# A decoder layer in three passes: positions taken in strips of every eighth, a conv over 16 phases, and late weights prepared in DRAM

**Profiler page.** One profiled execution on the slowest core, in us unless ns is written; L12 is line 12 of the kernel. 1 busy time (PEld: TensorE's weight loads), 2 busy tenths in 40 slices (PEclk: granted clock), 3 DMA queues, 4 the chain that ended last, 5 costly groups with the idle time before them and its releaser, 6 DMA issues.

```text
span 1529.5 us, 20241 instructions; the slowest of 8 cores (1490.7 to 1529.5 us)
## 1 busy us (share of the span) xinstructions
PE 1404.7 (92%) x6674; PEld 639.7 (42%) x6674; DVE 787.1 (51%) x1307; ACT 470.5 (31%) x793; POOL 195.5 (13%) x198
## 2 busy tenths in 40 slices
PE   3588999999999999999999999926999999999997
PEld 0344455544444444444444444402444444444443
DVE  2246655527455363737263544426455656756744
ACT  0222333324232423233242323104223333333331
POOL 2011110013020020202020202020000000000000
PEclk9889999999999999999999999957888999999999
DMA  9999999361221303040303006975262374343331
GB/s 289 154 183 175 196 174 233 71 164 69 71 68 39 99 27 112 1 138 1 96 15 95 17 28 131 148 177 165 68 167 70 111 179 124 110 133 116 111 115 78
DMA packets 169044, 172.74 MB, mean 113 GB/s; under 512 B 103760, under 2 KB 145008, under 8 KB 163696
## 3 DMA queue, kind: packets, MB, share of 16 engines
q1 hardware_dynamic: 143536, 149.41, 35.0%
q0 software_dynamic: 25408, 22.05, 11.8%
HBM read 142.05 MB, written 50.36 MB: 126 GB/s over the span
## 4 chain that ended last, share of the span: by engine, by line
PE 79%; DVE 7%; DMA 6%; SPq 4%; issue 3%; ACT 0%; POOL 0%; DVEq 0%; ACTq 0%; POOLq 0%
PE ps L290 56%; PE ps L296 15%; PE ps L412 5%; SPq L1098 4%; DMA sb_W<-w_in 3%; PE ps L305 2%; DMA sb_W<-w_ada 2%; DVE sb_t L841 1%; DMA sb_xs<-w_o 1%; DVE sb_t L796 1%; PE ps L376 1%; DVE sb_us L937 1%; PE ps L422 1%; DVE sb_xs L801 0%; DVE sb_us L836 0%
## 5 line engine op out<-in xcount | busy, mean ns | idle before, releaser
L290 PE MATMUL ps<-sb_hT,sb_W 128*128 128x512 bf16 x3064 | 711.3, 383 | 12.3 <-DMA sb_W<-w_in 7.1
L290 PEld LDWEIGHTS ps<-sb_hT,sb_W 128*128 128x128 bf16 x3064 | 299.2, 99 | 361.6 <-issue 39.7
L964 POOL TENSOR_TENSOR sb_rstd<-sb_tmp,sb_neghalf 128x1 f32<-128x1 f32 x96 | 72.3, 753 | 936.4 <-DVE sb_tmp L890 484.8
L290 PE MATMUL ps<-sb_us,sb_W 128*128 128x512 bf16 x512 | 118.9, 383 | 37.3 <-DVE sb_ms L871 27.3
L290 PE MATMUL ps<-sb_aT,sb_W 128*128 128x512 bf16 x512 | 131.4, 409 | 13.5 <-ACT sb_Cb L564 8.3
L974 POOL TENSOR_TENSOR sb_W<-sb_cst,sb_xs 128x640 bf16<-128x640 f32 x64 | 90.9, 1444 | 307.5 <-PE ps L412 260.6
L290 PE MATMUL ps<-sb_W 128*128 128x512 bf16 x512 | 125.8, 396 | 3.6 <-DVE sb_W L922 3.6
L296 PE MATMUL ps<-sb_W,sb_hT 128*128 128x512 bf16 x512 | 114.3, 379 | 0.0
L767 DVE TENSOR_SCALAR sb_aT<-ps,sb_cols 128x512 bf16<-128x512 f32 x64 | 48.0, 750 | 128.2 <-PE ps L412 128.2
L868 DVE SCALAR_TENSOR_TENSOR sb_ms<-ps,sb_sg 128x512 bf16<-128x512 f32 x56 | 38.7, 691 | 105.0 <-PE ps L290 105.0
L290 PEld LDWEIGHTS ps<-sb_us,sb_W 128*128 128x128 bf16 x512 | 49.8, 98 | 100.5 <-issue 42.7
(11 more groups left out here) (121 smaller groups left out, 1347.4 us busy)
## 6 DMA issues: line engine op xcount, KB each, us to landing
sb_W<-w_in POOLq DMA_DIRECT2D x12, 1024.0 KB, 26.6
sb_hT<-hT_d SPq DMA_DIRECT2D x12, 1024.0 KB, 9.1
sb_xs<-x SPq DMA_DIRECT2D x16, 512.0 KB, 10.6
sb_W<-w_ada SPq DMA_DIRECT2D x8, 1024.0 KB, 20.5
hT_d<-sb_hT SPq DMA_DIRECT2D x8, 1024.0 KB, 6.9
sb_W<-a_d SPq DMA_DIRECT2D x8, 1024.0 KB, 11.9
y_d<-sb_aT SPq DMA_DIRECT2D x16, 512.0 KB, 2.9
mb_d<-sb_ms SPq DMA_DIRECT2D x16, 512.0 KB, 4.1
```

The source lines that it names most:

```text
L290: last = pe.matmul(bank[:, :], w[:, kc, lc * 128:(lc + 1) * 128], src[:, kc, :], start=(kc == 0), stop=(kc == 7))
L964: pool.tensor_tensor(out=rstd1[k][:, :], in0=tmp1[k][:, :], in1=neghalf[:, 0:1], op=ALU.pow).then_inc(p_pow, 1)
```

**Old kernel.**

| | us |
|---|---|
| median of the runs (2) | 1526.58 |
| the profiled execution | 1531.28 |
| its span on the slowest core (7) | 1529.5 |
| spans of the 8 cores | 1490.7 to 1529.5 |
| PE busy on core 7 | 1404.7 (92%) |
| DVE, ACT, GpSimd busy | 787.1, 470.5, 195.5 |
| first matmul of the first pass, core 7 | 55.8 |
| `zb(0)` starts, core 7 | about 329 |
| last job of the second pass that ran without a gap | ends about 992 |

**Computes.**

```python
def reference(x, c, ...):            # x (8, 4096, 1024) f32, one layer
    shift, scale, gate = split(c @ w_ada + b_ada, 3)
    h = rmsnorm(x, g_pre) * (1 + scale) + shift
    p = h @ w_in                     # 1024 -> 8 * 1024: val, glu, zA, u, v, zB, gA, gB
    a = val * sigmoid(glu)
    y = depthwise_causal_conv(a, conv_w, width=31) + conv_b
    y = silu(layernorm_over_channels(y)) * silu(zA)
    yA = y @ w_conv_out
    v = layernorm(gelu(v))
    s = tril(W_s) @ v + b            # per head (8), inside chunks of 128 positions
    yB = (gelu(u) * s * silu(zB)) @ w_sgu_out
    merged = sigmoid(gA) * yA + sigmoid(gB) * yB
    x = x + gate * (merged @ w_o)
    return rmsnorm(x, g_final)
```

**Modification.**

**Strips.** A tile of the first and last pass is now every eighth position (8m+i for tile i, 512 rows of x with a stride of 8 rows). The second pass keeps 512 neighbouring positions, whose columns are ordered in 8 pieces of 64. So the tensors that pass between them are written or read in pieces: `hT_back` is 8 DMAs of 128 partitions x 8 pieces x 64 elements (128 bytes), `mb_store` 8 DMAs of the same shape. `a_write` (2 per tile) and `y_load` (1 per tile) become rows of 1024 bytes. W_s, its mask and bias are permuted on the host. The `v` jobs take their stationary operand from `hv`, two buffers that DVE fills with `chunk_copy`, one copy per chunk.

**Conv over 16 phases.** A conv job covers two groups of 8 channels by 16 phases: 6 matmuls of 256 columns instead of 5 of 512. DVE evacuates in two halves, `taps` writes 768 elements instead of 640 (from bf16), with a ring of 5 instead of 6.

**Late weights.** GpSimd casts the six late slots from DRAM to DRAM (wl_d) in stages 1 to 3; w_o is scaled by `wo_step`, 16 small DVE instructions spread over stages 5 and 6, each behind the store of the one before. SP reads them all back in stage 7. Mean and rstd are transposed on PE (`mt`) and stored as 32 rows of 128.

**First two tiles.** The order is first half of tile 0 (all `gg`, then all `gv`), transposes of tile 1, first half of tile 1, second half of tile 0, second half of tile 1. The four slots arrive whole. `x_load(1)` is issued right behind w_ada. The `gb` jobs run 4 ahead of `yb` instead of 3, the `o` jobs one place later.

```diff
-NP = 8
...
+NP = 16
...
-NQ = 5
+NQ = 3
+NTAP = 2 * NQ * 128
...
+UNITS = [(0, 0), (1, 0), (0, 1), (1, 1)] + [(i, h) for i in range(2, NT) for h in range(2)]
...
+    jobs += [("gg", 0, j) for j in range(4)] + [("gv", 0, j) for j in range(4)] + [("tr", 1, kc) for kc in range(8)]
...
-        jobs += [("gb", i, 0), ("s", i, 6), ("gb", i, 1), ("s", i, 7), ("gb", i, 2)]
+        jobs += [("mt",)] if i == NT - 1 else []
+        jobs += [("gb", i, 0), ("s", i, 6), ("gb", i, 1), ("s", i, 7), ("gb", i, 2), ("gb", i, 3)]
         for j in range(8):
-            jobs += [("gb", i, j + 3)] if j + 3 < 8 else []
+            jobs += [("gb", i, j + 4)] if j + 4 < 8 else []
...
+            def v_job(i, c, half):
+                if half == 0:
+                    pe.wait_ge(d_hv, 4 * i + c + 1)
+                bank = begin("v", i, c, half)
+                for kc in range(8):
...
+            def first_half():
+                arrived(0, 0)
+                stepwise(0)
+                for j in range(1, 4):
+                    channels(begin("gg", 0, j), slot(0), j, hT[0])
+                arrived(0, 1)
+                for j in range(4):
+                    channels(begin("gv", 0, j), slot(1), j, hT[0])
+                for kc in range(8):
+                    transpose(1, kc)
...
-                w = wkr[:, (g % NSLOT) * 640:(g % NSLOT) * 640 + 640]
-                for q in range(NQ):
-                    last = pe.matmul(bank[:, :], w[:, q * 128:(q + 1) * 128], zum[b % 2][:, g % 8, 4 - q:4 - q + T],
-                                     start=(q == 0), stop=(q == NQ - 1))
+                w = wkr[:, (g % NSLOT) * NTAP:(g % NSLOT + 1) * NTAP]
+                for h in range(2):
+                    for q in range(NQ):
+                        k = h * NQ + q
+                        last = pe.matmul(bank[:, h * MP:(h + 1) * MP], w[:, k * 128:(k + 1) * 128],
+                                         zum[b % 2][:, 2 * (g % 8) + h, 2 - q:2 - q + MP],
+                                         start=(q == 0), stop=(q == NQ - 1))
...
+            def wo_step(k):
+                kc, half = k // 2, k % 2
+                dve.wait_ge(l_wof[half], 16 * (kc + 1))
+                if k > 0:
+                    dve.wait_ge(l_wos, 16 * k)
+                sl = slice(half * 512, (half + 1) * 512)
+                dve.scalar_tensor_tensor(out=wos[:, :], in0=grow[:, sl], scalar=0.5, in1=gateb[:, sl],
+                                         op0=ALU.mult, op1=ALU.mult).then_inc(d_wos, 1)
...
-                                  scalar2=None, op0=ALU.add).then_inc(d_y, 1)
+                for h in range(2):
+                    sl = slice(h * MP, (h + 1) * MP)
+                    last = dve.tensor_scalar(out=yr[:, g % 8, sl], in0=bank[:, sl],
+                                             scalar1=cols[:, 64 + 2 * g + h:65 + 2 * g + h],
+                                             scalar2=None, op0=ALU.add)
+                last.then_inc(d_y, 1)
...
+            def chunk_copy(i, c):
+                if c == 0:
+                    dve.wait_ge(l_hr[i % 2], 128 * (i // 2 + 1))
+                elif c >= 2:
+                    dve.wait_ge(pe_job, at[("v", i, c - 2, 1)] + 1)
+                src = hT[i % 2].rearrange("q k (p m) -> q k p m", p=NS)[:, :, :, c * 16:(c + 1) * 16]
...
                     for n in range(8):
                         conv_out(8 * i + n)
+                        if n in (2, 4):
+                            chunk_copy(i, n // 2 - 1)
+                        if n in (1, 4, 7):
+                            wo_at(i, ("zb", n))
...
-            pool.wait_ge(l_ada[5], 16)
-            for k in range(2):
-                for h in range(2):
-                    arrive_half(2 * k, h)
-                    arrive_half(2 * k + 1, h)
+            pool.wait_ge(l_ada[4], 16)
...
-                    first = (4, 8, 6, 10, 12)[q - 1]
+                if q in (3, 5, 6):
+                    first = {3: 4, 5: 8, 6: 6}[q]
+                    pool.wait_ge(pe_job, at[("ada", 0)] + 1)
                     arrive(first, first + 1)
+            pool.wait_ge(pe_job, at[("tr", NT - 2, 7)] + 1)
+            pool.dma_start(out=cwp, in_=cwp_d).then_inc(l_cwp, 16)
+            arrive(10, 11, 12, 13)
             pool.wait_ge(l_cwp, 16)
             pool.wait_ge(pe_job, at[("gv", NT - 1, 7)] + 1)
             for g in range(NSLOT):
                 if i == 0:
...
-                    for kind in LAST:
-                        pool.dma_start(out=slot(LAST[kind]), in_=column_block(kind)).then_inc(l_cw[kind], 16)
                 for c in range(4):
...
+            def mb_store(i, j):
+                sp.wait_ge(d_mb, 8 * i + j + 1)
+                sp.dma_start(out=pieces(mb_d, j, i), in_=msA[:, j, :].rearrange("q (p m) -> q p m", p=NS)
+                             ).then_inc(l_mbw, 16)
...
-                sp.dma_start(out=hTt[i % 2].ap(), in_=hT_d[i]).then_inc(l_hr[i % 2], 16)
+                for kc in range(8):
...
+            def wo_turn(i, n):
+                if i in (5, 6):
+                    k = 8 * (i - 5) + n
+                    sp.wait_ge(d_wos, k + 1)
+                    sp.dma_start(out=wl_d[6 + k % 2, :, k // 2, :], in_=wos[:, :]).then_inc(l_wos, 16)
+                    if k + 2 < 16:
+                        wo_row(k + 2)
...
+            def y_load(i):
+                if i >= 2:
+                    sp.wait_ge(d_sub, 8 * (i - 2) + 8)
+                sp.dma_start(out=yraw[i % 2], in_=y_d[:, 2 * i:2 * i + 2, :].rearrange("(j q) p m -> q j (p m)", q=128)
+                             ).then_inc(l_y[i % 2], 16)
...
-            sp.wait_ge(l_wh[1][0], 16)
             x_load(1)
...
+            sp.wait_ge(l_wt[1], 16)
+            hT_store(0)
+            a_write(0, 0)
...
+                    sp.wait_ge(pe_job, at[("zb", NT - 1, 7)] + 1)
+                    sp.wait_ge(pe_stat, NG // 4)
+                    sp.wait_ge(l_pc, 16 * len(LAST))
...
+                    last_piece(("win", 4))
+                    last_piece(("win", 5))
                     sp.wait_ge(l_yw, 32 * NT)
...
                     hT_load(0)
+                    last_piece(("win", 12))
+                    last_piece(("win", 13))
...
-                    for kc in range(3, 8):
-                        wo_row(kc)
-                mb_store(i, 0)
+                    y_load(1)
+                    last_piece(("wco", 0))
+                    last_piece(("wco", 1))
+                    sp.wait_ge(d_mr, 1)
+                    sp.dma_start(out=mean_d.rearrange("(k m) -> k m", m=128), in_=mrow[0:32, :]).then_inc(l_mw, 16)
+                    sp.dma_start(out=rstd_d.rearrange("(k m) -> k m", m=128), in_=mrow[32:64, :]).then_inc(l_mw, 16)
+                    sp.wait_ge(l_wos, 16 * 16)
+                    sp.dma_start(out=wo[0], in_=wl_d[6]).then_inc(l_wo[0], 16)
+                    sp.wait_ge(d_vn, 4 * NT)
+                    sp.dma_start(out=wo[1], in_=wl_d[7]).then_inc(l_wo[1], 16)
+                    sp.dma_start(out=gfin, in_=gfin_d).then_inc(l_gfin, 16)
+                    sp.wait_ge(l_mw, 32)
+                    sp.wait_ge(p_wk, NG)
+                    m_load(0)
+                    m_load(1)
```

More of the change, by code:

```diff
@@ L156, in build_nc @@
     t32a = [t32t[:, 0, :], t32t[:, 1, :]]
+    hv = [t32t[:, k, :].bitcast(BF16).rearrange("p (k t) -> p k t", k=8) for k in range(2)]
     sg = [sgt[:, k, :] for k in range(4)]
@@ L240, in build_nc @@
     l_m = [sem("l_m%d" % k) for k in range(2)]
-    l_m01 = [sem("l_m01_%d" % k) for k in range(2)]
     l_mb = sem("l_mb")
@@ L270, in build_nc @@
     stat_buf = lambda key: {"x": 6, "v": 0, "o": 2}[key[0]] + key[2] % {"x": 4, "v": 2, "o": 4}[key[0]]
-    sg_groups = [("gg", i) for i in range(NT)]
+    sg_groups = [("gg", NT - 1)]
     for _i in range(NT):
@@ L298, in tokens @@
                 last.then_inc(pe_job, 1)
+            def v_job(i, c, half):
[3 more added lines that the diff above has]
+                for kc in range(8):
+                    last = pe.matmul(bank[:, :], hv[c % 2][:, kc, :], slot(8 + half)[:, kc, :],
+                                     start=(kc == 0), stop=(kc == 7))
+                last.then_inc(pe_job, 1)
             def transpose(i, kc):
@@ L449, in _ @@
                 transpose(0, kc)
-            for i in range(NT):
-                glu(i)
+            first_half()
+            for unit in UNITS[1:]:
+                glu(*unit)
             for i in range(NT):
@@ L708, in gate_part, with wo_at @@
                     ins.then_inc(d_gp, 1)
[L710 to L724 removed]
+            def wo_step(k):
[6 more added lines that the diff above has]
+                                         op0=ALU.mult, op1=ALU.mult).then_inc(d_wos, 1)
+            def wo_at(i, place):
+                if i in (5, 6):
+                    wo_step(8 * (i - 5) + WO_PLACES.index(place))
+            row_steps = {}
+            for q in range(2, NT):
+                if q == 2:
```

(56 more changed lines are left out.)

463 lines of the change are left out of this document (220 added, 243 removed).

**Forecast.** TensorE was taken to bound the second pass. Terms without the seam sum to -17; with the seam core 7 gives 1437 and core 3 1449, the slowest deciding: 1448 us, range 1418 to 1486.

**Effect.** New time over old: 0.967, so faster.

The change takes 1479.8 us (median of 11 runs), the kernel before 1529.2 in the same session (10 runs). The ratio is 0.967, 95% interval 0.962 to 0.972: faster. Medians here are of all runs, while ratios leave out those that a lower granted clock on part of the chip made longer (one die over 1% longer than the other, or the run over 1.5% above the fastest of its kernel), so kernels are compared by their ratios. The time lies inside the forecast range (1418 to 1486), 32 us above the number forecast (1448). The profiled run of the change took 1482.1 us.

A forecast was written before the change was run, and what follows sets the result against it.

The forecast's parts named there:

- Conv, -27.6: Second pass: six matmuls of 256 columns take 0.65 us, 0.43 less per job, over 64 conv jobs: -27.6 us.
- DVE between v and yb, -6: Second pass: 0.6 us more wait before s, none before yb, 0.9 less in 7 stages: -6 us (-10 to +5).
- wo_step in DVE's chain, +5: Stages 5 and 6: four wo_step of 0.685 us stand in DVE's chain, 2.5 us each stage: +5 us.
- First pass, -15: First two tiles: feeding two half tiles from two slots leaves less of the 28 us lost: -15 us (-28 to 0).
- Entry, +9 (0 to 20): Into the second pass: zb(0) waits 4 us for hT_back(0), plus 5 for late weight casts: +9 us.
- Stores of w_o in stages 5 and 6, +18: First wo_step store queues behind 17 us of pieces on SP; PE waits 9 us per stage: +18 us (0 to 24).
- Seam and last pass, -44 on core 3 and -76 on core 7: Between second and last pass: wo_part, casts and small y DMAs go, 4 us of loss left; last-pass tile stays 56 us.
- Cheap pieces: Rival: 13 ns per piece holds for reads; no stall in stages 5 and 6, half at entry; 1426 us, chance 0.2.
- Doubled pieces: Rival: 1 MB pitch doubles piece price, hT_back takes 36 us, three places wait 19 us more each; 1505 us, chance 0.06.
- The clock stays low after a shorter stall: Rival: 9 us gaps of stages 5 and 6 lower one die's clock, 25 us come back; 1474 us, chance 0.13.
- Mean and rstd: Rival at the seam: m_load(0) lands 15 us later, norm(0, 0) blocks DVE, PE stops; 1467 us, chance 0.1.
- Pieces pace the second pass: Rival: pieces at 78 ns make second-pass stages 94 us, total past 1557 us; chance 0.04.

The follow-up runs named there:

- contiguous reads: The change with hT_back reading each tile in one piece per partition row (1 KB rows) instead of eight 128-byte pieces; 1465.9 us, one run that counts.
- stores first: The change with hT_back(i+1) and a_load(i+1) of stages 5 and 6 issued behind the first two stores of prepared w_o; 1487.4 us, ratio 0.977.

**Why the prediction came out as it did.**

- *Conv, -27.6: right.* Six matmuls of 256 columns are 0.66 us from start to start:

```profile
669.05 0.82 PE L460 MATMUL ps<-sb_W 128*128 128x256 bf16 x6
669.71 1.89 PE L309 MATMUL ps<-sb_hT,sb_W 128*128 128x512 bf16 x8
```

- *DVE between v and yb, -6: right.* No wait before `yb` is left in stages 0 to 4 and 7, and 5.9 us in seven before `s`. Together with conv this makes the intervals 1-2 and 2-3 78.1 and 78.3 where 78 to 79 was forecast. The chain was not free of idle time as I wrote: the earlier trace rows has DVE wait 0.80 us for POOL before a `vn`. That wait stands in both kernels and changes nothing in the difference.
- *wo_step in DVE's chain, +5: right.* Where the stores are in time (contiguous reads; stores first on most cores) the intervals 5-6 and 6-7 are 80.9 us instead of 78.1, 5.6 together. The two waits of 0.7 us before `yb` belong here.
- *First pass, -15: right in sum.* On core 3 it ends at 325.2 us. Before, the first `vn` came at 364.6, which puts its `zb` jobs at 341.5 (23.1 earlier, as on core 7): 16 less. But not by my split: the start came 5 us later on average and 10 on core 3, not 3 (first `gg` at 54.9 to 63.5 us against 49.9 to 59.2), and less was lost behind it.
- *Entry, +9 (0 to 20): the step that failed.* It is 27.5 us on core 3, 12.0 to 27.5 over the cores. One of my signs of being wrong came with it: the first `zb` job starts after 345 us on five cores (352.7 on core 3). I counted `hT_back(0)` from its issue behind `a_write(7, 0)` and gave the casts 5 us. I did not see that the strips make it wait for the store of tile 7, and took neither the store (28.5 us on core 3, 5.4 without the casts) nor the issue (21.8, 9.8 without them) at its length beside casts. So the path was wrong and not only the size.
- *The fourth interval, a step that was left out of the sum: +11 to +17 (90.8 to 96.7 against 79.8).* I followed SP's queue in stages 5 and 6 behind the pieces and not in stage 4, where b_gate_bc stands behind the same eight DMAs.
- *Stores of w_o in stages 5 and 6, +18: the mechanism right, the size too large.* DVE waits 9.3 us for the store in stage 5:

```profile
767.49 8.42 SPq L1141 DMA_DIRECT2D sb_hT<-hT_d  x8
776.09 2.18 SPq L1170 DMA_DIRECT2D sb_W<-a_d  x1
778.36 4.00 SPq L1160 DMA_DIRECT2D wl_d<-sb_wos  x1
...
786.89 0.69 DVE L774 SCALAR_TENSOR_TENSOR sb_wos<-sb_xs,sb_gateb 128x512 bf16<-128x512 f32 x1 [9.28 <-DMA wl_d<-sb_wos]
```

but the pieces took SP 8.4 us there, with no cast in flight, and not 17, so the intervals 4-5 and 5-6 are only 4.0 and 5.6 us above their floors of 78.1 and 80.9 on core 3: 9.6.
- *Seam and last pass, -44 on core 3 and -76 on core 7: right within 4 us, in part by luck.* It was 40.1 and 72.6. That the tile of the last pass stays at 56.0 was wrong by 0.8, a gain of 5.6 in seven tiles, so the seam itself gave some 35 of the 44. That PE waits for w_o there was the last link only: the casts cost most of it. On core 7, 32 us of the 72.6 are what that core took longer than core 3 in the kernel before. I put this down to a clock that fell because PE stood still, and that cause is not shown (see the rivals). The forecast time rests on core 3 and does not use it.

The forecast for core 3 was 1449, its span is 1480.3, 31 us more: 18.5 at the entry, 16.9 in the fourth interval, 3.9 at the seam, less 8.4 in the stages with w_o (9.6 for 18), sum 30.9. That the measured time lies in the forecast range is luck in part: the range was made wide by other rivals, two losses that I had too small or not at all came to 35 us, and a term that was too large gave 8 back.

The rivals. *Cheap pieces* was near on the price (it had 7 us for a tile's reads): eight DMAs of pieces keep SP for 7 to 10 us when no cast is in flight. It was wrong that cheap pieces mean a short wait; they are cheap or dear by their neighbours. *Doubled pieces* fell for the same reason. The Trainium skill, DMA: Bandwidth & Descriptors, under Latency and other measured facts, has a row pitch of 4 MB slow a copy to half of its rate at 512 KB. No run here varies the pitch, so none shows such a loss or its absence at 1 MB; a price doubled by it did not come. *The clock stays low after a shorter stall* fell at the longest stall of the run (core 3: PE busy, granted clock, DMA share, GB/s):

```profile
325.00:352.00 27.00, 0.24 (x2) 0.57 0.61 99
352.00:400.00 48.00, 44.69 (x254) 0.96 0.44 106
400.00:500.00 100.00, 99.49 (x553) 1.00 0.27 55
```

After 27 us of standing still the clock is at its upper level, 2.4 GHz, again within the next stretch. The 162 us at 0.83 behind the seam of before were on two cores of eight, 6 and 7. Their waits for DVE were the longest (27.8 and 27.3 us), while the other six, with 16.5 to 24.1 us, had 0.99 to 1.00 in the same stretch. As 27.5 us of waiting in the change were followed by 1.00, the length of the gap alone does not explain it, and the cause stays open. *Mean and rstd* were in time: their stores land within 1.5 us and DVE waits for no DMA at the seam. *Pieces pace the second pass* and *the halves save nothing* did not come.
